# Six own-token column groups of the input projection: one fp32 product in two 64-row strips, in place of split products

## The edit

Light weights are no longer split. GpSimd adds the high and low parts of the own tokens back to whole fp32 values once, into the place of the old parts. Each light unit is now two fp32 products with 64 stationary columns, the even contraction tile into rows 0 to 63 of the bank and the odd one into rows 64 to 127. The products wait for the load itself; ScalarE keeps only the issue of the loads. The later stage that adds rows r and r + 64 is as it was.

```diff
@@ modulation_and_input_projection
-        own = sb("h_own_parts", [P, KT, 2 * OWN], F32R)
+        own_place = nc.sbuf_base
+        own = sb("third_high", [P, KT, 2 * OWN], F32R)
         light = take(LIGHT_STAGES, LIGHT)
         l_parts = sb("light_parts", [P, 2, LIGHT], F32R)
-        l_hi, l_lo = l_parts[:, 0], l_parts[:, 1]
+        own_whole = nc.alloc_sbuf_tensor_at("h_own", [P, KT, OWN], F32, offset=own_place)
@@ gpsimd
-            for l in range(8 * LIGHT_GROUPS):
-                pool.wait_ge(z["l_hi"], l + 1)
-                if l >= 1:
-                    pool.wait_ge(z["l_used"], l)
-                nc.gpsimd.tensor_tensor(l_lo, light[:, l % LIGHT_STAGES], l_hi.bitcast(F32), ALU.subtract).then_inc(z["l_lo"], 1)
+            pool.wait_ge(z["h_lo"], 2 * KT)
+            wait_multiplied(pool, END - 3)
+            nc.gpsimd.tensor_tensor(own_whole[:], k.h_hi[:, :, 0:OWN].bitcast(F32), k.h_lo[:, :, 0:OWN].bitcast(F32), ALU.add).then_inc(z["own"], 1)
@@ scalar
-            def light_hi(l):
-                if l >= 1:
-                    act.wait_ge(z["l_used"], l)
-                    if l + LIGHT_STAGES - 1 < 8 * LIGHT_GROUPS:
-                        load_light(l + LIGHT_STAGES - 1)
-                act.wait_ge(s_l[l % LIGHT_STAGES], 16 * (l // LIGHT_STAGES) + 16)
-                a(l_hi, light[:, l % LIGHT_STAGES], ACT.Copy).then_inc(z["l_hi"], 1)
+            def next_light(l):
+                act.wait_ge(z["l_used"], l)
+                if l + LIGHT_STAGES - 1 < 8 * LIGHT_GROUPS:
+                    load_light(l + LIGHT_STAGES - 1)
...
-                    a(own[:, :, 0:OWN], k.h_hi[:, :, 0:OWN].bitcast(F32), ACT.Copy).then_inc(z["own"], 1)
-                    a(own[:, :, OWN:2 * OWN], k.h_lo[:, :, 0:OWN].bitcast(F32), ACT.Copy).then_inc(z["own"], 1)
@@ tensor
             def light_unit(l):
-                pe.wait_ge(z["l_lo"], l + 1)
+                pe.wait_ge(s_l[l % LIGHT_STAGES], 16 * (l // LIGHT_STAGES) + 16)
...
                 for t in range(2):
                     kt, w = 2 * (l % 8) + t, slice(t * 512, (t + 1) * 512)
-                    mm(p_own[:], own[:, kt], l_hi[:, w], start=kt == 0, stop=False)
-                    product = mm(p_own[:], own[:, kt], l_lo[:, w], start=False, stop=kt == KT - 1)
+                    side = slice(t * OWN, (t + 1) * OWN)
+                    product = mm(p_own[side, :], own_whole[:, kt], light[:, l % LIGHT_STAGES, w], start=kt < 2, stop=kt >= KT - 2)
```

More of the change, by code:

```diff
@@ L329, in modulation_and_input_projection @@
         names = ("small small_too c_sig c_act c_hi c_parts ones sq sqd ss ln rstd mod_lo mod_used row col mod gain g h_hi h_lo "
-                 "own l_hi l_lo l_used acc mod_sum")
+                 "own l_used acc mod_sum")
         z = {n: sem("p1_" + n) for n in names.split()}
@@ L513, in _ @@
                     wait_multiplied(act, END - 3)
-                    a(own[:, :, 0:OWN], k.h_hi[:, :, 0:OWN].bitcast(F32), ACT.Copy).then_inc(z["own"], 1)
-                    a(own[:, :, OWN:2 * OWN], k.h_lo[:, :, 0:OWN].bitcast(F32), ACT.Copy).then_inc(z["own"], 1)
                     for l in range(LIGHT_STAGES):
                         load_light(l)
-                    light_hi(0)
                 tiles = len(plan.tiles[s // 4])
@@ L527, in _ @@
                         if l + 1 < 8 * LIGHT_GROUPS:
-                            light_hi(l + 1)
+                            next_light(l + 1)
                         if l % 8 == 7:
@@ L680, in light_unit @@
             def light_unit(l):
-                pe.wait_ge(z["l_lo"], l + 1)
+                pe.wait_ge(s_l[l % LIGHT_STAGES], 16 * (l // LIGHT_STAGES) + 16)
                 if l == 0:
-                    pe.wait_ge(z["own"], 2)
+                    pe.wait_ge(z["own"], 1)
                     pe.wait_ge(z["mod"], MOD1_CHUNKS)
```

## The program it belongs to

```python
h = rmsnorm(x, norm1_g[l]) * (1.0 + sc1) + sh1
hc = rmsnorm(xc, norm1_g[l]) * (1.0 + csc1) + csh1
parts = jnp.split(h @ w_in[l], IN_SPLITS, axis=-1)
cparts = jnp.split(hc @ w_in[l], IN_SPLITS, axis=-1)
...
x = x + g1 * (jnp.concatenate([hg_lat, da_lat], axis=-1) @ w_out[l])
x = x + g2 * peer(rmsnorm(x, norm2_g[l]) * (1.0 + sc2) + sh2, ...)   # product keys, then gathered experts
```

## The kernel as it stood

| | before |
|---|---|
| median of 3 runs | 1562.18 us (1560.62 to 1981.69) |
| profiled execution, its own time | 1551.57 us |
| span of its slowest core | 1550.0 us (cores 1522.2 to 1550.0) |
| TensorE matmul busy | 1010.8 us, 65% |
| VectorE, ScalarE, GpSimd busy | 910.5, 379.7, 554.6 us |
| DMA | 389.51 MB, mean 251 GB/s |

### Profiler output for the unedited kernel

How to read it: one execution, slowest core, us unless ns; L and a number is a source line. 1 busy time by engine, 2 the same in 40 slices (tenths; PEclk the granted TensorE clock), 3 DMA queues, 4 the chain that set the end, 5 groups by cost and what they waited for, 6 DMA issues and landing times. The chain is left out here.

```text
span 1550.0 us, 14781 instructions; the slowest of 8 cores (1522.2 to 1550.0 us)
## 1 busy us (share of the span) xinstructions
PE 1010.8 (65%) x4666; PEld 742.3 (48%) x4666; DVE 910.5 (59%) x1030; ACT 379.7 (24%) x458; POOL 554.6 (36%) x309
## 2 busy tenths in 40 slices
PE   2678899989999999698889998888720000000005
PEld 0244487767778778587678776662310000000000
DVE  4586756265665423564634531832359988677776
ACT  5555532224331325244231211321100000000001
POOL 4535404333333322221110001710136758577650
PEclk8689998988999999898899998989865555555555
DMA  9877667589785754566565664589999999999994
GB/s 295 269 225 221 213 195 225 168 288 301 268 294 203 245 175 146 161 199 186 183 201 170 205 222 128 191 267 338 338 327 342 333 343 341 334 340 341 337 338 156
DMA packets 91446, 389.51 MB, mean 251 GB/s; under 512 B 9480, under 2 KB 28744, under 8 KB 55976
## 3 DMA queue, kind: packets, MB, share of 16 engines
q1 hardware_dynamic: 53864, 211.82, 42.2%
q0 software_dynamic: 18432, 134.23, 25.3%
q10 hardware_dynamic: 19072, 42.51, 8.0%
HBM read 369.61 MB, written 18.92 MB: 251 GB/s over the span
## 5 line engine op out<-in xcount | busy, mean ns | idle before, releaser
L1648 PE MATMUL p_rows<-x_own,twice_identity 64*64 64x512 f32 x8 | 7.8, 1080 | 356.0 <-DVE h L1780 356.0
L418 POOL TENSOR_TENSOR light_parts<-arena,light_parts 128x1024 fp32r<-128x1024 f32 x48 | 124.6, 2595 | 284.9 <-ACT light_parts L480 284.9
L1528 POOL DMA_INDIRECT ring<-in_u,expert x64 | 114.4, 1787 | 169.5 <-PE p_rows L1599 99.7
L1648 PEld LDWEIGHTS p_rows<-x_own,twice_identity 64*64 64x64 f32 x8 | 1.1, 202 | 361.5 <-issue 361.5
L1745 DVE SCALAR_TENSOR_TENSOR mod_scale<-ring,h 128x2048 f32<-128x2048 f32 x64 | 146.7, 2293 | 36.4 <-DMA ring<-in_u,expert 31.4
L154 PE MATMUL p_proj_bank<-h_hi,win_hi 128*128 128x512 f32 x384 | 162.2, 422 | 1.1 <-PEq L302 0.7
L1528 POOL DMA_INDIRECT ring<-in_v,expert x64 | 139.0, 2172 | 58.3 <-DVE mod_gate L1780 23.3
L155 PE MATMUL p_proj_bank<-h_lo,win_hi 128*128 128x512 f32 x384 | 157.6, 410 | 0.0
L156 PE MATMUL p_proj_bank<-h_hi,win_lo 128*128 128x512 f32 x384 | 156.2, 407 | 0.0
L171 PE MATMUL p_proj_bank<-win_hi,h_hi 128*128 128x512 f32 x384 | 154.3, 402 | 0.0
L612 DVE SCALAR_TENSOR_TENSOR arena<-arena,c_act 128x512 f32<-128x512 f32 x135 | 140.7, 1042 | 22.9 <-DMA arena<-in_w_ada 9.5
(11 more groups left out here) (274 smaller groups left out, 2068.1 us busy)
## 6 DMA issues: line engine op xcount, KB each, us to landing
arena<-in_w_ada SPq DMA_DIRECT2D x52, 1024.0 KB, 7.6
win_stage<-in_w_in SPq DMA_DIRECT2D x38, 1024.0 KB, 10.4
mod_half<-in_w_ada SPq DMA_DIRECT2D x56, 512.0 KB, 4.7
arena<-in_w_in ACTq DMA_DIRECT2D x48, 512.0 KB, 6.7
win_stage<-in_w_ada SPq DMA_DIRECT2D x16, 1024.0 KB, 7.0
ring<-in_w_out SPq DMA_DIRECT2D x16, 1024.0 KB, 11.8
ring<-in_w_query SPq DMA_DIRECT2D x16, 1024.0 KB, 30.9
x_all<-in_x SPq DMA_DIRECT2D x4, 1024.0 KB, 19.2
```

The lines of the kernel that those rows point to most:

```text
L418: nc.gpsimd.tensor_tensor(l_lo, light[:, l % LIGHT_STAGES], l_hi.bitcast(F32), ALU.subtract).then_inc(z["l_lo"], 1)
L1528: nc.gpsimd.indirect_dma_start(ring[row_place(n)][:], None, dram[table], bass.IndirectOffsetOnAxis(expert[:, pick:pick + 1], 0)).then_inc( ...
```

## A guess before measuring

The prediction took TensorE to bound the kernel where the change acts: 24 us more for light units less 14 us of waits made it 10 us longer, 1562 to 1572 us. It said 1570 us, range 1550 to 1594 us.

## Timing with the edit

Change in run time: -1.0%.

The changed kernel takes 1543.28 us (median of 5 runs, 1542.74 to 1608.84) against 1560.62 us of the kernel before beside it; the ratio is 0.990, 95% interval 0.987 to 0.993, some 15 us less. It had been predicted at 1570 us, between 1550 and 1594. In some executions of any of these kernels one die runs at a lower clock and the time is some per cent longer (1608.84 and 1981.69 us here); every ratio and its interval leave these out, the medians of all runs do not.

What follows compares the result with a forecast made beforehand.

Steps and rivals of the forecast that it cites:

- The stage is bound by TensorE, idle only where a light product waits: Between 205 and 600 us TensorE is busy 376.66 of 395 us; nearly all the missing 18.3 us precedes light products.
- loads would keep 4 us of the waits: Ahead of light products, some waits return as waits for loads, so 14 us of 18 are counted as gained.
- The price of these waits is their idle time: Dropping GpSimd's 48 subtractions and ScalarE's 48 roundings is worth only the 18.1 us that TensorE's light products wait.
- A light unit has three instruction times, 1.4 us, since its first and last instruction have no partner: On TensorE, about 1.3 us plus 0.1 us for changes of form, against 0.91 us; 24 us more in 48 units.
- the forecast's rival: In light units, a lone pair of strips doesn't overlap: twice 1.14 us, 66 us more, 1614 us; slower by over 2%: 0.15.
- Nothing behind the stage gives the time back: After the light stage, what TensorE gains or loses in it reaches the kernel's end in full.
- A faster VectorE matters little: VectorE's 1042 ns operations may get shorter as GpSimd falls silent, but VectorE is busy only 202 of 395 us.

## Afterwards

### Why the prediction was wrong

The forecast was 10 us longer, in the range 1550 to 1594 us; measured was 1543.28 us, ratio 0.990 (0.987 to 0.993), 15 us shorter. **The main cause of the gain is that TensorE's light products no longer wait behind ScalarE's queue.** With the split products kept and only the waits taken away, along with the repeated rounding and subtracting, the kernel took 0.981 of the time before (0.969 to 0.993); with the change made and ScalarE's rounding, GpSimd's subtraction and TensorE's wait for it put back it took 1.001 (0.995 to 1.007). Beside the changed kernel on the same chip, the waits put back cost the mean core 15 us (1541.8 against 1526.6).

- *The stage is bound by TensorE, idle only where a light product waits.* That held. The idle time from the first to the last light product fell from 19.2 to 2.6 us in the mean of the cores, 16.6 us, where 14 had been counted. That loads would keep 4 us of the waits was wrong: no light product waited for its load.
- *The price of these waits is their idle time.* This step failed. After an idle time of 7.28 us TensorE ran at a granted clock of 0.50, its level of 1.2 GHz, and products started 0.43 us apart instead of 0.23, for some 4 us; the light products, which come right behind each wait, paid part of it: 428 ns each in the mean, 390 ns with the waits gone. The cleanest price comes from two traces whose light stretch has no time at the level of 0.81: the changed kernel with the old waits put back, and the changed kernel with GpSimd kept busy. The first has a light stretch 21 us longer, of which 15 us are more idle time and 7 us are what it lost in the 14 us that it was busy at half clock. In the kernel before, the half clock held for 12 to 15 us, which is 6 to 7 us lost, where nothing had been put. The Trainium skill, TensorE: Matmul & The Clock Gate, Part 1, says that the array's clock falls to half after idle time and rises again with work; the trace agrees, with 0.50 behind the wait.
- *A light unit has three instruction times, 1.4 us, since its first and last instruction have no partner.* This step failed too. The four weight loads of a unit lie within 0.20 us, the strips start together, and the unit has two instruction times of 0.43 us. It costs 1.21 us against 0.91 for the split one: 0.30 us more, 14 us in 48 units, where 0.5 us and 24 us had been put. With both tiles in one strip a unit cost 2.07 us, so the strips side by side are worth 0.86 us a unit. The 1.14 us at which the forecast's rival priced a lone fp32 product had been read at a granted clock of 0.82, so even that case was put too high. The Trainium skill, TensorEngine Tiling (Array Packing), Key Properties, says that tiles load weights and multiply in parallel and that a change of the tiling mode drains the engine; the first agrees with this trace, and the second fits the 0.36 us of the 1.21 that are more than two instruction times, though no run here tells the change of tiling from the change between fp32r and fp32. On one chip the split products without waits had a mean core of 1512.7 us and the changed kernel 1526.6 us, at nearly the same granted clock (0.811 and 0.810): 14 us, the same as the 48 units.
- *Nothing behind the stage gives the time back.* This failed in part. Behind the light units TensorE was busy at a granted clock of 0.81 for 52 to 145 us in the traces without the waits and for 0 to 36 us in those with them, and the rest of the heavy work took 349 to 356 us, not 345 to 349. In the first pair of traces this took back 5 of the 11 us that the light stretch had gained.
- *A faster VectorE matters little.* That held. Its sums fell from 1042 to 751 ns, but with GpSimd kept busy and the sums at 1022 ns the ratio was still 0.986 (0.979 to 0.993).

The sum by what was measured, for the light stretch of the first pair of traces: 14.4 us for the units, less 16.6 us of idle time, less 5 us of half clock (12 us busy at 0.50 before, 2 after), is 7 us less; the traces show 11 us less (366 to 355). One more us is less time at 0.81 (63 to 58 us), and some 3 us are open. So the two terms that decided the sign were the units, put at 24 us and worth 14, and the waits, put at 14 us and worth about 22.

What stays open is the level of 0.81, which makes single traces differ and doesn't follow the waits. The kernel before spent 63 and 78 us of its light stretch there, which cost it 12 to 15 us; the split kernel without waits spent none. That, beside 15 to 19 us of idle time and 5 to 6 us of half clock, makes up the 32 to 38 us between their light stretches. The whole products with the old waits spent none either, which goes with their costing just 3 us of the mean core over the kernel before (1538.6 to 1541.8) where 14 us of longer units were due; their granted clock over the whole span was 0.817 in the mean of nine runs, and 0.809 in four of the kernel before. What brings this level on was not tested.

The mean core of the first pair of traces gained only 1.8 us (1533.8 to 1532.0), while the time, which is that of the slowest core, fell by 15: the light stretch gave 10.5 us, but it began 2.5 us later, as TensorE was busy at 0.81 for 28 us of the opening against 3 us in the kernel before (the three kernels made from the changed one, with the same opening, began within 0.5 us of the kernel before), and 6 us were lost behind it. In the next round of runs the mean core gained 12 us (1538.6 to 1526.6). The slowest core lay 17.6 us above the mean in the kernel before (5 runs) and 10.6 us in the changed one (8 runs), so a part of the gain may be that cores stall less unevenly; but the split kernel without waits had 15.4 us, and so this isn't shown.

### What to carry to other kernels

When an in-order engine prepares data for two streams, look at what stands ahead of the cheap one: here TensorE waited for a light rounding that stood behind a heavy load it had no need of, and taking that dependence away paid for products that cost a third more. Price a wait of TensorE by the starts that follow it too: here 15 us of idle time cost 22. When gaps are closed, look for a lower granted clock in the next stretch before counting the whole gain, and before a difference in clock is put down to a change, see how long each level held in more than one trace. Two products of 64 columns in two strips run in the time of one even as a lone pair, but the change of form around them has a price of its own, here 0.36 us a unit.

### What the runs showed of the hardware

- Three levels of granted clock appear in short stretches of the two first traces: 1.00 with starts 0.227 us apart (fp32r, 512 columns), 0.81 with 0.262 us, 0.50 with 0.43 us. Which of the first two holds changes within a stage while TensorE stays busy throughout, as at 403.3 us in the changed kernel. With both tiles of a unit in one strip, the light stretch of 380 us ran at 1.00 on eight busy cores and the next one at 0.87. The Trainium skill, TensorE: Matmul & The Clock Gate, Part 1, tells of a current limit that holds a die at 13/16 while three or more cores run dense matmuls; the level of 0.81 agrees, the 380 us at 1.00 do not.
- An fp32 product with 64 stationary columns and 512 moving ones is two instructions, 0.43 us apart at a granted clock of 1.00. Two such products took 1.21 us between full-array products when each had its own strip, and 2.07 us in one strip.
- A VectorE sum with two inputs in SBUF took 1042 ns beside GpSimd subtractions and 751 ns without, 1022 ns with them put back. The Trainium skill, SBUF — State Buffer, Who interferes with whom, says that such an operation contends with a GpSimd operation that reads SBUF; the trace agrees.
